# RWKV mixing: per-tile preparation and closing inside one scan over the four head pairs

### What is the reference?

```python
decay = exp(-DECAY_SCALE * sigmoid(w0 + tanh(dw) @ w_up))
a = sigmoid(a0 + da @ a_up)
g = sigmoid(dg) @ g_up
kk = heads(k * k_k)
kk = kk / max(sqrt(sum(kk * kk, -1)), 1e-12)
k = k * (1 + (a - 1) * k_a)
def step(S, inp):                       # per head, S is 64 x 64
    sa = S @ kk_t
    S = S * w_t - sa (kk_t * a_t)^T + v_t k_t^T
    return S, S @ r_t
s_last, o = lax.scan(step, s0, xs)
on = (o - mean(o)) * rsqrt(var(o) + GN_EPS) * lnx_w + lnx_b   # per head
out = (on + sum(r * k * r_k, -1) * v) * g
```

### What does the change do?

One scan goes over all 32 tiles of the four pairs, a new tile every 7 slots, without a break between pairs. Each tile is prepared in the 7 slots before it enters, in steps over 128 columns, and closed in 6 slots after its last stage. The decay and `a` rows of all pairs are made ahead of the scan. The sample's tokens of all four pairs are done together in 26 steps inside the last pair's slots. Strips come six to a pair in the last seven slots of its period, and 14 in the last pair, every third slot. The transposes of a tile move from its first stage to its second; one PSUM bank serves both tiles for them. The state of a pair is zeroed in the scan.

```diff
+def slots():
+    for s in range(-TILE_LAG, TILE_LAG * (N_ALL - 1) + N_STAGE + N_POST):
+        n, i = divmod(s, TILE_LAG)
+        old = (n - 1, i + TILE_LAG) if 0 < n <= N_ALL and i + TILE_LAG < N_STAGE else None
+        new = (n, i) if 0 <= n < N_ALL else None
+        prep = (n + 1, i) if n + 1 < N_ALL else None
+        g, t = divmod(s - N_STAGE, TILE_LAG)
+        post = (g, t) if 0 <= g < N_ALL and t < N_POST else None
+        step = s - SAMPLE_FIRST if 0 <= s - SAMPLE_FIRST < SAMPLE_STEPS else None
+        yield s, old, new, prep, post, step
...
+        for s, old, new, prep, post, step in slots():
+            for tile in (old, new):
+                if tile:
+                    scalar_rwkv_stage(ac, led, m, act, cp, *tile)
+            if prep:
+                scalar_rwkv_prep(ac, led, m, act, *prep)
+            if post:
+                scalar_rwkv_post(ac, led, m, act, *post, prep)
+            if step is not None:
+                scalar_few(ac, led, m, act, step)
+            fill(late)
+            late = PLAN.get(s, ())
...
+def scalar_rwkv_prep(ac, led, m, act, g, r):
...
+    if r == 0:
...
+        act(m.SQ, m.Z[:, j % 2, 1, cols], ACT.Square, ("prep_sq", g), scale=m.vec("rwkv_k_k", j))
+        act(m.Am, m.LWA[:, 1, j, cols], ACT.Identity, ("prep_am", g), scale=m.vec("rwkv_k_a", j), bias=m.kac[:, j:j + 1])
+    elif r == 1:
...
+        act(m.E1[:, g % 3, :, 1:C64 + 1], m.Lc.rearrange("p (c t) -> p c t", c=2), ACT.Exp, scale=-DECAY)
+        act(m.E2, m.Lc, ACT.Exp, ("e_l", g), scale=DECAY)
+    elif r == 3:
+        ac.wait_ge(*when("kk_clamped", g))
+        act(m.RN, m.RN, ACT.Ln, scale=KK_SCALE)
+        act(m.RN, m.RN, ACT.Exp, ("kk_norm", g), scale=-0.5, bias=m.eps[:, 2:3])
+
+def scalar_rwkv_post(ac, led, m, act, g, t, prep):
...
+    elif t == 3:
+        if prep:
+            ac.wait_ge(*when("kk_clamped", prep[0]))
+        if g:
+            ac.wait_ge(*when("qn_used", g - 1))
+        ac.wait_ge(*when("var_sum", g))
+        act(m.RV, m.banks[:, 5, P:2 * P], ACT.Ln, ("var_read", g), scale=1.0 / C64, bias=m.eps[:, 1:2])
+        act(m.RV, m.RV, ACT.Exp, ("gn_std", g), scale=-0.5)
...
+def vector_rwkv_prep(led, m, V_, g, r):
...
+    if r == 0:
...
+        do(m.nc_vector.tensor_tensor_scan(m.Lc, m.rowm, m.LWA[:, 0, j, cols], 0.0, M, ALU.add), ("prep_lc", g))
+    elif r == 1:
+        ve.wait_ge(*when("prep_am", g))
+        tt(KA[:, 0, :], m.Am, Zk, M)
+        stt(m.RK, Zr, m.vec("rwkv_r_k", j), KA[:, 0, :], M, M, ("rk_ready", g))
+    elif r == 2:
+        ve.wait_ge(*when("kk_sum", g))
+        ts(m.RN, around[:, 0:P], KK_MIN, ALU.max, steps=[("kk_clamped", g)])
+        ve.wait_ge(*when("e_l", g))
+        tt(chunks(KR[:, 1, :]), chunks(Zr), E1[:, :, 1:C64 + 1], M)
+    elif r == 4:
+        ve.wait_ge(*when("kk_norm", g))
+        stt(m.KN, Zk, m.vec("rwkv_k_k", j), m.RN, M, M)
+        tt(KA[:, 1, :], m.KN, m.LWA[:, 1, j, cols], M)
+        tt(chunks(KR[:, 0, :]), chunks(m.KN), E1[:, :, 0:C64], M)
+        ve.wait_ge(*when("bonus_sum", g))
+        tt(m.BON[:, g % 4, :], around[:, 2 * P:3 * P], Zv, M, ("bon", g))
+    elif r == 5:
+        tt(KA, KA, mid(m.E2, 2), M)
+        tt(KB.rearrange("p i (c t) -> p i c t", c=2), KA.rearrange("p i (c t) -> p i c t", c=2),
+           E1[:, :, C64:C64 + 1].unsqueeze(1).to_broadcast([P, 2, 2, C64]), M, ("prep_done", g))
+
+def vector_rwkv_post(led, m, V_, g, t):
...
+    if t == 1:
+        ve.wait_ge(*when("mean_sum", g))
+        stt(QO, around[:, 0:P], -1.0 / C64, QO, ALU.mult, ALU.add, ("centered", g))
+    elif t == 4:
+        ve.wait_ge(*when("gn_std", g))
+        tt(QO, QO, m.RV, ALU.mult, ("qn_used", g))
+        stt(QO, QO, m.vec("rwkv_lnx_w", j), m.BON[:, g % 4, :], ALU.mult, ALU.add)
+    elif t == 5:
+        ve.wait_ge(*when("gate_sum", g))
+        stt(m.mT[:, j, cols], QO, m.vec("rwkv_lnx_b", j), around[:, 3 * P:4 * P], ALU.add, ALU.mult, ("mix_tile", g),
+            *([("rwkv_done",)] if g == N_ALL - 1 else []))
...
+def tensor_rwkv_around(pe, led, m, mm, i, prep, post):
...
+    if i == 1:
+        if post:
+            pe.wait_ge(*when("qo_sq", q))
+            sums(1, m.bd1[:, :], m.SQo, ("var_sum", q))
+        if prep:
...
+            sums(0, m.bd1[:, :], m.SQ, ("kk_sum", g))
+    elif i == 3:
+        if post:
+            pe.wait_ge(*when("var_read", q))
+        if prep:
+            pe.wait_ge(*when("kk_clamped", g))
+            sums(2, m.bd1[:, :], m.RK, ("bonus_sum", g))
+        if post:
+            j, _, cols = place(q)
+            sums(3, m.lorw[:, 1, j * P:j * P + P], m.sgd[:, cols], ("gate_sum", q))
+    elif i == TILE_LAG - 1 and post:
+        pe.wait_ge(*when("rw_free", q))
+        sums(0, m.bd1[:, :], m.QO[:, q % 2, :], ("mean_sum", q))
```

More of the change, by code:

```diff
@@ L313 @@
 N_TILE, N_STAGE, TILE_LAG = TP // P, 13, 7
-FILL = (2, 1, 1, 1, 1, 1, 2, 0, 0, 0, 0, 0, 0)
+N_ALL = N_PAIR * N_TILE
+N_POST = 6
 S_TM, S_D2, S_D4, S_D8, S_F, S_L1, S_L2, S_M1, S_M2, S_XY, S_ZQ, S_C0, S_C1 = range(N_STAGE)
[L318 to L349, removed]
@@ new lines, in fill_plan @@
+def fill_plan():
+    plan, period = {}, TILE_LAG * N_TILE
+    for j in range(N_PAIR - 1):
+        first, last = (period * j if j else -TILE_LAG), period * (j + 1) - TILE_LAG
+        steps = [("z", j + 1, *divmod(i, KT)) for i in range(3 * len(CHUNKS) * KT)]
+        for s in range(first, last):
+            plan[s] = steps[len(steps) * (s - first) // (last - first):len(steps) * (s + 1 - first) // (last - first)]
+        for s, n in enumerate(ada_batch(j), last):
+            plan.setdefault(s, []).append(("ada", n, 0, 0))
+            plan.setdefault(s + 1, []).append(("turn", n, 0, 0))
+    for i, n in enumerate(ada_batch(N_PAIR - 1)):
+        s = period * (N_PAIR - 1) + 3 * i + 1
+        plan.setdefault(s, []).append(("ada", n, 0, 0))
+        plan.setdefault(s + 1, []).append(("turn", n, 0, 0))
+    return plan
@@ new lines, in fill_banks @@
+def fill_banks():
+    bank, before, last, u = {}, {}, {6: None, 7: None}, 0
+    for s in sorted(PLAN):
+        for kind, x, n, k in PLAN[s]:
+            unit = ("z", x, n) if kind == "z" else ("ada", x)
+            if unit in bank:
+                continue
+            b = 6 if kind == "ada" and x in ada_batch(N_PAIR - 1) else 6 + u % 2
+            bank[unit], before[unit], last[b], u = b, last[b], unit, u + 1
+    return bank, before, last
+PLAN = fill_plan()
+BANK, BEFORE, LAST_ON = fill_banks()
@@ L352, with unit_free, place, sets_before_scan @@
+def unit_free(unit):
+    if unit is None:
+        return ("mod_biased", ADA_FIRST - 1)
+    return ("z_copied", unit[1], unit[2]) if unit[0] == "z" else ("mod_biased", unit[1])
+def place(g):
+    j, k = divmod(g, N_TILE)
+    return j, k, slice(k * P, k * P + P)
+def sets_before_scan():
+    yield from (("z", 0), ("z", 1), ("z", 2), ("lw", 0), ("la", 0), ("z", 3), ("lw", 1), ("la", 1), ("z", 4))
+    for j in range(2, N_PAIR):
+        yield from (("lw", j), ("la", j))
 class Memory:
@@ L387, in __init__ @@
         self.eye = self.msk[:, 0, C64:P]
[L388 removed]
+        self.msk4 = sb("msk4", [N16, 5, N16])
         self.vecT = sb("vecT", [P, P])
@@ L892, in _, with fill @@
         norm_sums((0, 0))
-        dense_tiles(AT_IN, 1, m.hT, norm_steps(0, 0))
-        def fill(j, steps):
-            for kind, n, k in steps:
+        def fill(steps):
+            for kind, x, n, k in steps:
+                unit = ("z", x, n) if kind == "z" else ("ada", x)
+                bank = BANK[unit]
                 if kind == "turn":
[L898 to L915, removed]
@@ L947, in gate_tile @@
-        def gate_tile(j):
-            js = slice(j * P, j * P + P)
-            ptile(lambda k: m.lorw[:, 1, js], lambda k: m.sgd, kts=1)
-        def sample_ada(j):
-            n, ks = ada_batch(j, "tail")[0], iter((3, 7))
-            if j < N_PAIR - 1:
-                pe.wait_ge(*when("z_copied", j + 1, 8))
-            def some(count):
-                for _ in range(count // 2):
-                    k = next(ks, None)
-                    if k is not None:
-                        ada_sums(n, k)
-            return some
@@ new lines, in _ @@
+        for kind, n in sets_before_scan():
+            if kind == "z":
+                z_tile(n)
+            else:
+                decay_tile(n, kind == "la")
+        free_banks()
+        for s, old, new, prep, post, step in slots():
+            for tile in (old, new):
+                if tile:
+                    tensor_rwkv_stage(pe, led, m, mm, tr, *tile)
+            tensor_rwkv_around(pe, led, m, mm, s % TILE_LAG, prep, post)
+            if step is not None:
+                tensor_few(pe, led, m, mm, tr, step)
+            fill(PLAN.get(s, ()))
@@ L1029, in _ @@
+        pe.wait_ge(*when("few_out_copied"))
+        for j in range(N_PAIR):
+            last = tr(banks[0:C64, 7, j * P:j * P + P], m.SF[:, j, :])
+        last.then_inc(*sig("pe", ("states_turned",)))
         for k in range(ZT):
```

(234 more changed lines are left out.)

793 lines of the change are left out of this document (288 added, 505 removed).

### Where does the old version spend its time?

How to read it: one execution, slowest core, us unless ns; L and a number is a source line. 1 busy time by engine, 2 the same in 40 slices (tenths; PEclk the granted TensorE clock), 3 DMA queues, 4 the chain that set the end, 5 groups by cost and what they waited for, 6 DMA issues and landing times.

```text
span 2651.3 us, 45453 instructions; the slowest of 8 cores (2630.9 to 2651.3 us)
## 1 busy us (share of the span) xinstructions
PE 2288.4 (86%) x19647; PEld 1953.9 (74%) x19647; DVE 1221.2 (46%) x2220; ACT 686.0 (26%) x1245; POOL 75.7 (3%) x134
## 2 busy tenths in 40 slices
PE   3879879879778887869799999999999799967696
PEld 2546646546556776748799999999999798845596
DVE  3234454454464279842454554545455720162311
ACT  3432232242332211132341112111111511141101
POOL 1000000000000200000000000000000000013000
PEclk8789969889888988979899999999999899988898
DMA  7310120120232230012101110111101000115594
GB/s 230 107 56 18 34 89 3 49 74 18 66 104 90 66 97 1 1 48 96 48 26 54 33 64 32 48 48 48 49 33 64 16 33 33 64 72 173 186 285 136
DMA packets 150651, 185.07 MB, mean 70 GB/s; under 512 B 4634, under 2 KB 139297, under 8 KB 150196
## 3 DMA queue, kind: packets, MB, share of 16 engines
q1 hardware_dynamic: 142568, 161.54, 19.5%
q0 software_dynamic: 6992, 19.99, 2.4%
q10 hardware_dynamic: 892, 0.65, 0.1%
HBM read 176.01 MB, written 6.14 MB: 69 GB/s over the span
## 4 chain that ended last, share of the span: by engine, by line
PE 73%; DVE 15%; ACT 6%; issue 3%; DMA 3%; ACTq 1%; DVEq 0%; POOL 0%; POOLq 0%
PE banks L747 71%; DVE x_buffer L1618 3%; PE banks L751 3%; DVE work L1612 2%; DVE mix_buffer L1612 2%; ACT work L2439 1%; DVE w_lo L1612 1%; DVE x_buffer L1612 1%; DMA weight_ring<-in_w_ada 1%; ACT work L2442 1%; DVE mix_buffer L2336 1%; ACT x_buffer L2439 1%; ACT h_buffer L2439 1%; DVE h_buffer L1612 1%; DMA weight_ring<-in_diff_w_qkv 1%
## 5 line engine op out<-in xcount | busy, mean ns | idle before, releaser
L1618 DVE SCALAR_TENSOR_TENSOR x_buffer<-banks,modT,x_buffer 128x684 f32<-128x684 f32 (+2 forms) x408 | 234.5, 575 | 137.3 <-PE banks L747 125.8
L747 PE MATMUL banks<-h_hi,w_hi 128*128 128x342 f32 (+1 forms) x1152 | 248.6, 325 | 22.4 <-DVE h_lo L1612 19.6
L747 PE MATMUL banks<-h_buffer,weight_ring 128*128 128x342 f32 (+1 forms) x672 | 247.2, 492 | 7.4 <-ACT h_buffer L2439 7.4
L747 PE MATMUL banks<-h_lo,w_hi 128*128 128x342 f32 (+1 forms) x1152 | 247.7, 324 | 0.0
L747 PE MATMUL banks<-h_hi,w_lo 128*128 128x342 f32 (+1 forms) x1152 | 247.5, 324 | 0.0
L1612 DVE TENSOR_TENSOR work<-work 128x1028 f32<-128x1028 f32 (+6 forms) x131 | 102.6, 783 | 271.6 <-ACT work L2439 268.2
L747 PEld LDWEIGHTS banks<-h_hi,w_hi 128*128 128x128 f32 x1152 | 197.2, 192 | 25.4 <-issue 25.3
L747 PE MATMUL banks<-work 64*64 64x64 f32 (+8 forms) x2618 | 176.8, 261 | 32.3 <-DVE work L1621 18.7
L747 PEld LDWEIGHTS banks<-h_hi,w_lo 128*128 128x128 f32 x1152 | 197.4, 192 | 0.0
L747 PEld LDWEIGHTS banks<-h_lo,w_hi 128*128 128x128 f32 x1152 | 197.3, 192 | 0.0
L747 PEld LDWEIGHTS banks<-work 64*64 64x64 f32 (+5 forms) x2618 | 127.3, 142 | 72.3 <-DVE work L1621 21.4
(11 more groups left out here) (281 smaller groups left out, 3539.5 us busy)
## 6 DMA issues: line engine op xcount, KB each, us to landing
weight_ring<-in_w_ada SPq DMA_DIRECT2D x48, 1024.0 KB, 5.7
weight_ring<-in_w_up SPq DMA_DIRECT2D x32, 1024.0 KB, 5.3
weight_ring<-in_w_down SPq DMA_DIRECT2D x32, 1024.0 KB, 6.1
weight_ring<-in_diff_w_qkv SPq DMA_DIRECT2D x12, 1024.0 KB, 5.3
weight_ring<-in_w_out SPq DMA_DIRECT2D x8, 1024.0 KB, 9.0
weight_ring<-in_w_in_ab SPq DMA_DIRECT2D x12, 512.0 KB, 5.5
x_spill<-x_buffer SPq DMA_DIRECT2D x1, 4112.0 KB, 22.8
x_buffer<-x_spill SPq DMA_DIRECT2D x1, 4112.0 KB, 16.8
```

What stands on the lines that cost most here:

```text
L747: return nc.tensor.matmul(out, lhsT, rhs, start=start, stop=stop)
L1618: do(v.scalar_tensor_tensor(out=out, in0=x, scalar=s, in1=y, op0=o1, op1=o2), *steps)
```

### What were the times without the change?

| | |
|---|---|
| time, median of 3 | 2665.82 us (2663.77 to 2666.24) |
| profiled execution | 2653.05 us |
| its span, slowest core | 2651.3 us |
| granted TensorE clock, mean of that core | 0.905 |
| PE busy | 2288.4 us (86%) |
| DVE busy | 1221.2 us (46%) |
| ACT busy | 686.0 us (26%) |
| chain that ended last | PE 73%, DVE 15%, ACT 6% |

### What was expected?

TensorE was taken as the scan's limit, with ScalarE's table loads the danger. Dissolved gaps 240 us, less 109 for TensorE's returning work and 86 for loads, gain 45 us: 2620 us, 8 times in 10 between 2560 and 2680.

### What happened to the run time?

Run time went up by 5.3%.

The changed kernel takes 2818.41 us (median of 4), against 2664.8 us of the kernel before. In some executions the cores of one die run longer at a lower granted clock; the ratios, and all times from here on, are of the others, which are 2801.04 and 2803.88 us for the changed kernel. The ratio of the two kernels is 1.0528, with a 95% interval of 1.0471 to 1.0585: 5.3% slower. The forecast was 2620 us, with a range of 2560 to 2680 us.

The account below looks back on a forecast made before the run.

Parts of the forecast that it names:

- how much of the loads reaches the path: ScalarE in the scan: four loads and four short passes, 6.2 us a tile, of which 2.7 us reach the path, 86 us.
- TensorE's fill work: In the scan's slots: TensorE's fill hides part of ScalarE's 6.2 us a tile, leaving 2.7 us on the path.
- what comes back of the gaps: Work computed between scans returns inside the scan; TensorE's share is about 31 us a gap, 109 us in all.
- the gaps and the last closing: Three stretches of about 70 us between pair scans and about 30 us after the last dissolve: 240 us.
- VectorE's passes fit under TensorE: In the scan: about 15 small VectorE operations, some 4 us a tile beside its 5.5 us, fit under TensorE.
- The other side: In the scan: ScalarE's 6.2 us of every tile stop the chain entirely, 198 us instead of 86, about 2733 us; slower 0.18.

### Why was the prediction wrong?

**The main cause is the table loads of ScalarE.** Each of the 32 tiles takes a logarithm and an exponential twice, and each switch loaded a table, 1.28 us: 151 loads in all instead of 31. With one hand-placed load of a set that has both functions, and nothing else changed, 19 loads were left, and the kernel went from 1.0528 to 0.9965 times the kernel before (2801 or 2804 us against 2636 or 2644 us). Between the first and the last tile there were 124 loads, 159 us, and then none; in the two traces this part of the scan is 161.5 us shorter. The whole loss against the kernel before was about 140 us (5.3%). In the kernel before, 128 such loads with the two functions on one column cost 120 to 130 us (ratio 1.0492, 1.0408 to 1.0575); the same passes without the switch cost nothing (0.999).

**The step that failed first: how much of the loads reaches the path.** The prediction saw the loads, counted 6.2 us of ScalarE a tile, and let 2.7 us a tile, 86 us in all, reach the path. It was 161.5 us in the scan, 5.0 us a tile, as much as the 124 loads themselves; by the ratios of the whole kernel it was some 150 us. The 2.7 us had no row behind it: TensorE's fill work was to hide the rest, and the two slots were put at little over 1 us, where a tile of 14.3 us in seven slots gives 2.0 us (1.5 us in the last pair). The fill ran out first, since the copies stand behind the functions in ScalarE's program: at 410.63 to 413.92 us ScalarE loads and computes, then copies three results out of PSUM. VectorE had waited 2.30 us for these, and TensorE, whose fill had ended at 413.64, waited 1.08 us for VectorE. TensorE's busy time in 100 us fell from 96 to 80, and its granted clock from 1.00 to 0.86; the kernel before with the loads alone shows the same 80 us and 0.86, and with one table set the clock in that stretch is 1.00 again. That part of the clock is thus a consequence of the loads, and belongs to their price. In the last pair the clock stays at 0.80 with one table set, against 0.99 before, and with the strips taken out of the slots, too, it is 0.79; so something else than loads or strips lowers it there, and the runs do not say what. Of the Trainium skill, the page "ScalarE: Activation LUTs" says under "Table sets: the hidden batching unit" that a logarithm and an exponential need one load, since one set holds both. This holds in the trace only where that set was loaded by hand; by itself each pair of functions brought two loads. Under "What ACT_TABLE_LOAD costs" the same page of the Trainium skill gives 1283 ns for a load and a drain of about 1380 ns with it. The trace has the 1283 ns and no such drain: a load starts 0.01 us after the function ahead of it, and the next function 0.02 us after the load.

**The second step: what comes back of the gaps.** The prediction took 240 us for the gaps and the last closing, gave back 109 us for TensorE's work in them, and so expected 131 us before the loads. With the loads out of the way the gain is 0.35% (ratio 0.9965, 0.995 to 0.998), some 9 us. That the gaps go was right: the three distances between tiles at a pair's change fell from 242 to 115 us in sum, 127 us. But the tiles inside the first three pairs got longer, 17.7 instead of 14.3 us, 70 us in all, and those of the last pair 21.6 instead of 10.8 us, 75 us. What lies ahead of the first tile and behind the last got some 26 us shorter: the scan is 17.5 us longer than before (636.5 against 619.0), the profiled span 8.8 us shorter (2642.5 against 2651.3). Each figure is of one traced execution, on its slowest core.

**The claim behind it: VectorE's passes fit under TensorE.** The prediction added them to VectorE's busy time, 4 us beside 5.5 us a tile, and put that beside TensorE's. Busy time alone did not show the cost. With one table set, three passes of 0.93 us a tile in sum, done twice, made the kernel some 55 us longer, while VectorE was busy for 74 of 110 us. The trace has eight small passes in a row ahead of the one copy that TensorE's next products wait for, for 2.00 us. The passes stand in the row of steps between the engines, tile for tile. Why the price is nearly twice their length is open; TensorE's granted clock fell from 1.00 to 0.95 with them.

**The strips** were charged only with TensorE's work. Taken out of the slots, with one table set, they shorten the scan by 80 us, where their products alone are some 56 us at full clock (an estimate: 32 times the 1.8 us of the kernel before). Eight of the 32 were in the slots before, too. Without any strip the tiles are still longer than before: 17.7 us over the 24 distances of the first three pairs and their changes, where a tile inside a pair took 14.3 us, and 18.7 instead of 10.8 us over the seven of the last pair; that is 137 us in all. The sum by these traces, without the loads, is then: the gaps gave 225 us of the forecast's 240 (199 us at the three changes of pair beyond a tile of 14.3 us each, 26 us ahead of the scan and behind it), and what moved into the slots cost 217 us instead of 109, 80 of them for the strips and 137 for the longer tiles. How the 137 us divide was not tried one by one: beside VectorE's passes there are ScalarE's, the five added products of TensorE a tile, the sample's 26 steps in the last pair, and the transposes that moved to the second stage with one PSUM bank for both tiles.

**The other side** was named, at a chance of 0.18 for slower: all 6.2 us of a tile stop the chain, 198 us, 2733 us. It was the right mechanism with nearly the right size, 161.5 us for the loads; the time came out higher still, because only some 9 of the 131 us on the other side of the sum were there.

### What carries over to other kernels?

Where work moves from passes over all columns into steps per tile, count what each engine pays per step and not per column: a change of activation table costs the same for 128 columns as for 1028, and three loads between two pairs became four a tile. An engine's idle share did not show whether a pipelined slot had room: what mattered was which copy another engine waits for and what stands ahead of it in program order. When a trace shows two functions loading a table in turn, look for one set that has both before anything else is moved; here that was one line and 150 to 160 us.

### What was not expected of the hardware?

One table load by hand did not put an end to the automatic ones; they were left out just where the loaded set served, 151 became 19. The load occupies ScalarE alone, 1.283 us each time, and yet the granted clock of TensorE shows it: from 400 to 500 us it was 1.00 in the kernel before, and 0.86 with the loads, in two different kernels. And with the strips in one row behind the scan, TensorE was granted 0.50 (1.2 GHz, the lower of its two levels) over 100 us in which it was busy for 66 us. DMA moved 262 GB/s there at a busy share of 0.90, and yet the trace has TensorE wait for weights only once (6.7 us), and for a ScalarE pass 23 times, 28.2 us in all.
